# The first sequence's values product moved into the set-up, and two down pieces split inside the last up chunk

### What is the reference?

```python
kp = pool_k[page_table]...; vp = pool_v[page_table]...     # 8 sequences, 8 pages each, two kinds
...
a = (p[:, :, 0] - lam * p[:, :, 1]).astype(v.dtype)
return jnp.einsum('bhqk,bkhe->bqhe', a, v)
...
x = x + merge(h, oa, ob, w_gate_l, w_oa, w_ob, w_o)         # gates: sigmoid(h @ w_gate)
u = h @ w_up
ext = jnp.concatenate([prev.astype(u.dtype), u], axis=1)
c = conv_b
for i in range(CONV_W):
    c = c + conv_w[i] * ext[:, i:i + L]
gate, val = jnp.split(c, 2, axis=-1)
return (jax.nn.silu(gate) * val) @ w_down, ext[:, L:]
```

### What was edited?

The sums and the values product of sequence 0 move from the first pass of the loop to step `u == 1` of the set-up, ahead of gate tile 1 and of the first half of the key scores of sequence 1. On SyncE's queue, the values of sequence 1 are asked for ahead of the first half of the keys of sequence 2. In the last up chunk, ScalarE makes the upper parts of down pieces 0, 1 and 2 after channels 1, 2 and 3 (pieces 0 and 1 after channels 2 and 3 before), and VectorE the lower parts of pieces 0 and 1 after channels 2 and 3 (piece 0 after channel 3 before).

```diff
             third = page_ids(2)
+            load_v(1, later)
             load_k(2, 0, third)
             for b in range(1, DB):
...
-                load_v(b, ids)
+                if b >= 2:
+                    load_v(b, ids)
...
                 p_second(u)
+                if u == 1:
+                    s_sums(0, 0)
+                    for half in range(2):
+                        s_values(0, 0, half)
                 if u == 2:
                     s_keys(1, 0)
                 p_gate(u)
...
-                s_sums(b, e)
-                s_values(b, e, 0)
+                if b >= 1:
+                    s_sums(b, e)
+                    s_values(b, e, 0)
                 if b < LAST:
                     s_stats(b + 1)
-                s_values(b, e, 1)
+                if b >= 1:
+                    s_values(b, e, 1)
...
-                    if c == 10 and q >= 2:
-                        upper_down(q - 2)
+                    if c == 10 and q >= 1:
+                        upper_down(q - 1)
...
             for p in range(2, 16):
-                upper_down(p)
+                if p >= 3:
+                    upper_down(p)
...
-                    if c == 10 and q == 3:
-                        lower_down(0)
+                    if c == 10 and q >= 2:
+                        lower_down(q - 2)
...
-            lower_down(1)
             lower_down(2)
```

### What does the profiler show before the change?

One profiled execution on the slowest core, in us unless ns is written; L12 is line 12 of the kernel. 1 busy time (PEld: TensorE's weight loads), 2 busy tenths in 40 slices (PEclk: granted clock), 3 DMA queues, 4 the chain that ended last, 5 costly groups with the idle time before them and its releaser, 6 DMA issues.

```text
span 616.7 us, 11654 instructions
## 1 busy us (share of the span) xinstructions
PE 567.1 (92%) x4426; PEld 483.2 (78%) x4426; DVE 393.9 (64%) x822; ACT 245.4 (40%) x537; POOL 62.1 (10%) x160
## 2 busy tenths in 40 slices
PE   5899989899999989879998997999999999799993
PEld 3899988676575665647576775999999999799993
DVE  4752476478686696866547435478788888744433
ACT  5553242433042131330440032475677666634321
POOL 1000002612112111210100000011111111100000
PEclk9999999899999999998999998899999999899997
DMA  8579994889999999999733564044565445273502
GB/s 291 149 254 376 372 303 144 290 284 345 379 380 384 379 383 381 379 385 348 274 102 137 192 217 137 1 137 136 173 202 170 136 145 171 62 231 123 183 1 77
DMA packets 107833, 142.06 MB, mean 230 GB/s; under 512 B 13181, under 2 KB 70665, under 8 KB 107788
## 3 DMA queue, kind: packets, MB, share of 16 engines
q1 hardware_dynamic: 58044, 87.22, 40.4%
q10 hardware_dynamic: 48976, 51.91, 25.5%
q0 software_dynamic: 768, 2.36, 1.2%
HBM read 137.50 MB, written 6.32 MB: 233 GB/s over the span
## 4 chain that ended last, share of the span: by engine, by line
PE 65%; DMA 11%; SPq 9%; DVE 7%; issue 3%; ACT 3%; DVEq 0%
PE ps L599 14%; PE ps L635 8%; PE ps L637 8%; PE ps L636 8%; DMA wbuf<-in_w_in 7%; SPq L463 5%; PE ps L943 4%; PE ps L945 4%; PE ps L944 4%; PE ps L774 3%; DMA arena_k<-in_cache_diff_k 3%; SPq L454 3%; PE ps L810 2%; SPq L446 2%; DVE arena_k L1303 2%
## 5 line engine op out<-in xcount | busy, mean ns | idle before, releaser
L635 PE MATMUL ps<-xhi,whi 128*128 128x288 f32 x328 | 97.2, 296 | 0.0
L636 PE MATMUL ps<-xlo,whi 128*128 128x288 f32 x328 | 96.9, 295 | 0.0
L637 PE MATMUL ps<-xhi,wlo 128*128 128x288 f32 x328 | 96.5, 294 | 0.0
L1303 DVE STREAM_TRANSPOSE arena_k<-arena_k 128x1024 f32<-128x1024 f32 x64 | 75.9, 1221 | 16.1 <-DMA arena_k<-in_cache_diff_k 16.1
L599 PE MATMUL ps<-hT,wbuf 128*128 128x288 f32 x256 | 67.9, 420 | 0.0
L637 PEld LDWEIGHTS ps<-xhi,wlo 128*128 128x128 f32 x328 | 61.8, 189 | 0.0
L636 PEld LDWEIGHTS ps<-xlo,whi 128*128 128x128 f32 x328 | 61.6, 188 | 0.0
L635 PEld LDWEIGHTS ps<-xhi,whi 128*128 128x128 f32 x328 | 61.5, 188 | 0.0
L599 PEld LDWEIGHTS ps<-hT,wbuf 128*128 128x128 f32 x256 | 48.9, 196 | 14.1 <-issue 1.8
L943 PE MATMUL ps<-fhi,dhi 128*128 128x288 f32 x176 | 53.3, 303 | 3.9 <-issue 3.9
L635 PE MATMUL ps<-xhi,phi 128*128 128x288 f32 x168 | 50.2, 299 | 2.9 <-DVE plo L1308 2.7
(11 more groups left out here) (246 smaller groups left out, 1130.1 us busy)
## 6 DMA issues: line engine op xcount, KB each, us to landing
arena_k<-in_cache_moba_k SPq DMA_DIRECT2D x64, 256.0 KB, 7.1
arena_k<-in_cache_diff_k SPq DMA_DIRECT2D x64, 256.0 KB, 9.0
wbuf<-in_w_up ACTq DMA_DIRECT2D x16, 1024.0 KB, 6.5
arena_v<-in_cache_moba_v SPq DMA_DIRECT2D x56, 256.0 KB, 8.4
arena_v<-in_cache_diff_v SPq DMA_DIRECT2D x56, 256.0 KB, 10.5
wbuf<-in_w_down ACTq DMA_DIRECT2D x8, 1408.0 KB, 6.3
wbuf<-in_w_in ACTq DMA_DIRECT2D x8, 1024.0 KB, 13.8
wbuf<-in_w_gate ACTq DMA_DIRECT2D x8, 1024.0 KB, 13.1
```

The source lines that it names most:

```text
L635: mm(ps[:, q, 0:TOK], high[:, k, :], xhi[:, k, :], start=(k == 0), stop=False)
L636: mm(ps[:, q, 0:TOK], high[:, k, :], xlo[:, k, :], start=False, stop=False)
L637: last = mm(ps[:, q, 0:TOK], low[:, k, :], xhi[:, k, :], start=False, stop=(k == DT - 1))
L1303: v.transpose(keys[:, g, :], keys[:, g, :]).then_inc(k_turned, 1)
```

### How long did it take before?

| | before |
|---|---|
| time, median of 3 | 617.62 us (613.15 to 618.18) |
| profiled execution, its own time | 619.14 us |
| its span in the trace | 616.7 us |
| granted TensorE clock, mean | 0.978 |
| PE / DVE / ACT / POOL busy | 567.1 / 393.9 / 245.4 / 62.1 us |
| DMA | 142.06 MB, mean 230 GB/s |

### What was expected?

The prediction took page loads to bound the sample loop and TensorE the stage from up to down. From 617.6 us, plus 0.3 for the set-up half, minus 3.3 for the down half, it forecast 614.6 us, range 609.0 to 619.0.

### Faster or slower?

New time over old: 1.0034, so close to no change.

| | before | after |
|---|---|---|
| time, median (20 runs each) | 616.92 us (613.05 to 619.85) | 619.32 us (616.49 to 621.52) |
| ratio, 95% interval | | 1.0034 (1.002 to 1.0048) |
| profiled execution, its own time | 619.14 us | 619.29 us |
| its span in the trace | 616.7 us | 617.4 us |
| granted TensorE clock, mean | 0.978 | 0.976 |

The kernel became slower by 0.34%, 2.1 us by the ratio (2.4 us between the medians). Busy times and bytes are the same to 0.2 us and 0.01 MB; what changed is when things happen. "Turning" a page of keys is its transposition on VectorE; the "selection" is VectorE's work that takes the maxima of a sequence's scores and picks the block of its cache that is masked out.

The account below looks back on a forecast made before the run.

Parts of the forecast that it names:

- some 1 us later: Sample loop, first pass: the loads that began at 157.74 us would come about 1 us later, TensorE regaining little.
- the 5 us of values product: Set-up, TensorE: the moved product, about 5 us, now stands ahead of the score of the second sequence's keys.
- the filled hole: Load queue, 128 to 133 us at 165 GB/s: earlier values would fill this slack, worth at most about 2.5 us.
- the hole reappears: Sample loop: earlier pages all landed before the later loads begin, so loading slackens again near 150 to 158 us.
- the half-clock stretch: Up to down: about 3.4 us at TensorE clock 0.50 behind the idle; a 2 us gap may avoid it, 1.7 us more.
- The other side: Whole kernel, slower case: key scores' 5 us delay reaches the end, only the down gap's 1.9 us is won; 621 us.

### Why the prediction failed

The prediction said 614.6 us: the set-up half (the values product of the first sequence moved ahead on TensorE, and the second sequence's values asked for earlier) costs 0.3 us, the down half (the down weights split earlier) gains 3.3. Measured were 619.32 us, a loss of 2.1 us.

**The main cause.** Asking for the second sequence's values ahead of the third sequence's keys on the one load queue makes those keys land late, and VectorE, which works in order, has the turning (transposition) of their page 0 ahead of the selection for the second sequence (the maxima of its scores and the block to mask). It waited 3.78 us for that page, TensorE 4.99 us for the selection, and the next loads of keys began at 164.09 instead of 157.74 us. The set-up half alone was 5.9 us slower than before (ratio 1.0096); with nothing changed but VectorE turning pages 0 and 1 behind the selection, the same half was level with before (1.0002), while that edit on the kernel before gained nothing (1.0015).

**The step that failed** was that the loads which began at 157.74, those of the fourth sequence's keys, would come "some 1 us later", which made the set-up half cost 0.3 us. They came 6.3 us later, and that half cost 5.9 us. With VectorE's wait taken away they came at 159.67, 1.9 us later, so it is the wait that the step left out. The prediction counted the new place of the values in the queue as a gain only. The 16 loads of values took the queue from 129.98 to 140.1 us, and page 0 of the keys, both loads issued by 141.1, released VectorE at 150.17, 9 us on; in the kernel before, that page was turned at 141.08 without a wait. The Trainium skill's page "DMA: Bandwidth & Descriptors", section "Queues, rings and completion order", says that each DMA engine takes a ring's descriptors in order, though a later one may finish first; the trace agrees with the order in that the keys landed behind the values that stood before them. The keys were also asked for late, at 140.26 instead of 133.32 us, and most of that is not the queue: with the product moved and the loads in the old order they were asked for at 138.19, but landed soon enough that VectorE did not wait.

The prediction also knew that VectorE leads in this pass and did not read VectorE's own order: between the statistics and the selection stands a turning of a page that the change made late. The Trainium skill's page "Perfetto Trace Analysis", section "Tensor Engine Instruction (MATMUL, LD_WEIGHTS)", calls VectorE, ScalarE and GpSimd strict FIFO; the trace agrees: TensorE's part of the statistics was done near 147 us, and the copy that takes it ran at 151.34, right behind the turning.

The key scores that release those loads came even later than the loads show. Before, they were done near 154.7 us, and SyncE, which issues the loads, was reading eight page numbers from 153.2 on, ahead of the loads at 157.74; after, they were done at 163.9, just ahead of the loads at 164.09. No run takes these reads away.

**What of the set-up half was right.** That the 5 us of values product ahead of the key scores cost time, and that the filled hole pays for it. With the product moved and the order of loads left as it was, the kernel was 4.3 us slower (1.0069); with the values asked for first and VectorE's wait taken away it was level, between 1.1 us faster and 1.4 us slower. So +0.3 us was a fair figure for this half without the wait, as far as these runs can tell.

**That the hole reappears** was right, but later than forecast: not 150 to 158 us, since the pages were still landing then (387 GB/s from 150 to 157), but 158 to 162 us at 67 and 53 GB/s.

**The down half** was right. TensorE's idle time ahead of the first down matmul went from 3.95 to 1.92 us and the half-clock stretch behind it is gone; alone, this half was 4.6 us faster (0.9926, 3.0 to 6.1 us) where 3.3 was forecast.

**The other side**, "the 5 us by which the key scores come later reach the end whole and the down gap alone is won", 621 us, came near in size by luck. That price is real when the loads keep their old order (4.3 us), but here the early values paid for it; what reached the end was VectorE's wait for a page, and the down half won its clock too.

Clock does not explain the loss. With the pages turned later TensorE has its stretch of low clock as well (0.76 from 150 to 157 us), and that kernel is level with before; the profiled executions of the set-up half with and without that edit had the same mean granted clock, 0.967, and took 618.66 and 624.13 us.

### What carries over to other kernels?

Asking for one buffer earlier on a shared queue asks for all behind it later: list the first consumer of every load that is pushed back, and what stands behind that consumer on its in-order engine. When work is moved ahead and loads are reordered to pay for it, the consumer's order has to move with them. And a change of two halves wants two measurements: here one half gained 4.6 us and the other lost 5.9.

### What did the runs show of the hardware?

Loads on one queue made later ones land later: the two loads of one page of keys, 256 KB each, took 3.0 and 4.1 us from issue to landing in the kernel before, and 8.5 and 9.4 us behind the 16 loads of values that the change put ahead of them.

TensorE, idle for 1.92 or 1.93 us ahead of the down pieces, kept clock 1.00 behind the idle time (both traces with the new down pieces); idle for 3.95 us, it fell to 0.50 within 2 us (all five traces with the old ones). But idle time of equal length did not always end alike: in the output projection the same 58 matmuls followed a wait of 2 us in the profiled executions of the kernel before and of the kernel after, and took 14.33 us at clock 1.00 before,

```profile
330.71 14.33 PE L599 MATMUL ps<-oT,wbuf 128*128 128x288 f32 x58 [2.03 <-DVE oT L1542]
```

and 16.02 us after, where the clock from 335 to 340 us was 0.69:

```profile
333.33 16.02 PE L601 MATMUL ps<-oT,wbuf 128*128 128x288 f32 x58 [2.02 <-DVE oT L1551]
```

The change touches nothing there. Of seven traces of this case five have 14.33 us in that place and two 16.02, the second of them from the kernel before with only the keys turned later. So 1.7 us of the difference between two single traces can come from the clock alone. The loop differs from trace to trace too: without a change in it, the same matmuls began at 330.71 us before and at 329.45 with the down half alone. Only the timed runs say which half is worth what.
